# Attention values: the high and low parts of a head stacked as one 128-column stationary

### Which function is being tuned?

```
s = q @ k.T * scale            (+ mask, sink or relative bias)
p = softmax(s)
o = p @ v                      # keys x 64 per head
...
y = concat(o) @ w_out
```

### What does the change do?

The values are stored with the high and low 64 columns of a head side by side. One stationary of 128 columns is then multiplied by the high and by the low transposed probabilities, two matmuls a key block. Rows 0 to 63 of the PSUM output hold the products with the high values, rows 64 to 127 those with the low values, low x low included. When a pair of units is done, ScalarE copies the lower 64 rows of PSUM to SBUF, VectorE adds the upper rows to them in SBUF, ScalarE copies the sum to the high part, and GpSimd subtracts to get the low part.

```diff
     def mixer_buffers(tag, off, nq, tq, nk, tk, nv, wv, order="qkv"):
...
+            if n == "v":
+                pair = at(f"{tag}_v", [nv, wv // HD, 2, HD], off, F32R)
+                out["vhi"], out["vlo"] = (pair[:, :, :, z, :] for z in range(2))
...
-    def head_out(i, n=1):
-        return ps[0:HD, 6 + i // 2 % 2, i % 2 * P:(i % 2 + n) * P]
+    def head_out(i, rows=slice(0, P), n=1):
+        return ps[rows, 6 + i // 2 % 2, i % 2 * P:(i % 2 + n) * P]
+
+    def sum_place(a, j):
+        return a["sums"][HALF_ROWS[a["units"][2 * j][1][1]], j % 2, :]
+
+    def v_pair(a, i, b):
+        c, x = a["units"][i]
+        return a["v"][:, x[4][b], a["vhead"](c, x)].rearrange("p z c -> p (z c)")
...
         def values(i):
...
-                pe.wait_ge(a["s_m_lo"], pairs_done(a, i // 2 - 1))
+                pe.wait_ge(a["s_sum"], pairs_done(a, i // 2 - 1))
...
-                    for j, (z, p) in enumerate(((0, 0), (0, 1), (1, 0))):
-                        mm = nc.tensor.matmul(head_out(i), a["v"][z][:, blocks[b], a["vcol"](c, x)],
-                                              a["pt"][p][:, i % 2, b * P:(b + 1) * P], start=b == 0 and j == 0,
-                                              stop=b == len(blocks) - 1 and j == 2)
+                    for p in range(2):
+                        mm = nc.tensor.matmul(head_out(i), v_pair(a, i, b), a["pt"][p][:, i % 2, b * P:(b + 1) * P], start=b == 0 and p == 0,
+                                              stop=b == len(blocks) - 1 and p == 1)
...
+        def out_part(j):
+            act.wait_ge(a["s_pv"], a["u0"] + 2 * j + 2)
+            if j >= 2:
+                act.wait_ge(a["s_m_lo"], pairs_done(a, j - 1))
+            nc.scalar.activation(sum_place(a, j), head_out(2 * j, HALF_ROWS[1], 2), ACT.Copy).then_inc(a["s_part"], 1)
+
         def out(j):
-            act.wait_ge(a["s_pv"], a["u0"] + 2 * j + 2)
-            nc.scalar.activation(out_place(a, j, 0), head_out(2 * j, 2), ACT.Copy).then_inc(a["s_o"], 1)
+            act.wait_ge(a["s_sum"], pairs_done(a, j + 1))
+            nc.scalar.activation(out_place(a, j, 0), sum_place(a, j), ACT.Copy).then_inc(a["s_o"], 1)
...
             if i >= 2 and i % 2 == 0:
-                out(i // 2 - 1)
+                out_part(i // 2 - 1)
+            if i >= 3 and i % 2 == 1:
+                out((i - 3) // 2)
...
-        def out_low(j):
-            dve.wait_ge(a["s_o"], pairs_done(a, j + 1))
-            nc.vector.tensor_tensor(out_place(a, j, 1), head_out(2 * j, 2), out_place(a, j, 0).bitcast(F32), ALU.subtract
-                                    ).then_inc(a["s_m_lo"], 1)
+        def out_sum(j):
+            dve.wait_ge(a["s_part"], pairs_done(a, j + 1))
+            nc.vector.tensor_tensor(sum_place(a, j), head_out(2 * j, HALF_ROWS[0], 2), sum_place(a, j), ALU.add
+                                    ).then_inc(a["s_sum"], 1)
...
     def att_pool(pool, a, beside=None):
...
+        def out_low(j, divided):
+            other_rows = a["units"][2 * j][1][1] == 1
+            if other_rows:
+                pool.wait_ge(a["s_norm"], a["u0"] + divided)
+            pool.wait_ge(a["s_o"], pairs_done(a, j + 1))
+            nc.gpsimd.tensor_tensor(out_place(a, j, 1), sum_place(a, j), out_place(a, j, 0).bitcast(F32), ALU.subtract
+                                    ).then_inc(a["s_m_lo"], 1)
+            if other_rows:
+                pool.wait_ge(a["s_m_lo"], pairs_done(a, j + 1))
+
         for i in range(1, a["n"]):
             att_divide(pool, a, i)
+            if i >= 5 and i % 2 == 1:
+                out_low((i - 5) // 2, i + 1)
             if beside:
                 beside(i)
+        for j in range(a["n"] // 2 - 2, a["n"] // 2):
+            out_low(j, a["n"])
```

More of the change, by code:

```diff
@@ L236, in write_program, with by_head @@
     wide_pt, narrow_pt = turned_buffers("wide", T), turned_buffers("narrow", S)
+    def by_head(v):
+        return v.rearrange("p t h c -> p (t h) c")
     def mixer_buffers(tag, off, nq, tq, nk, tk, nv, wv, order="qkv"):
@@ L242, in mixer_buffers @@
         for n in order:
+            if n == "v":
+                pair = at(f"{tag}_v", [nv, wv // HD, 2, HD], off, F32R)
+                out["vhi"], out["vlo"] = (pair[:, :, :, z, :] for z in range(2))
+                off += 8 * nv * wv
+                continue
             for part in ("hi", "lo"):
@@ L245, in mixer_buffers @@
                 off += 4 * int(np.prod(cols[n]))
-        return [out[n + part] for n in "qkv" for part in ("hi", "lo")], off
-    l0_qkv, _off = mixer_buffers("l0", Y, 4, T, 1, T, 6, P)
+        return [out[n + part] for n in "qkv" for part in ("hi", "lo")], pair, off
+    l0_qkv, l0_v, _off = mixer_buffers("l0", Y, 4, T, 1, T, 6, P)
     d_f = at("d_f", [4, T], _off)
@@ L252, in write_program @@
     assert _off + 16 * T == H
-    l1_qkv, _off = mixer_buffers("l1", XC, 8, S, 2, T, 6, 2 * P, "kvq")
+    l1_qkv, l1_v, _off = mixer_buffers("l1", XC, 8, S, 2, T, 6, 2 * P, "kvq")
     assert _off <= H
+    att_sums = [at(f"{tag}_att_sums", [2, 2 * P], off) for tag, off in (("l0", SCR + 12288), ("late", SCR + 7168))]
     l1_qs = [at(f"l1_qs{j}", [2, S], MODRAW + 8 * S * j, F32R) for j in range(2)]
     s_qs = [at(f"s_qs{j}", [2, S], MODRAW + 8 * BLK + 8 * S * j, F32R) for j in range(2)]
-    s_qkv, _off = mixer_buffers("s", XC, 4, S, 4, S, 4, 4 * P)
+    s_qkv, s_v, _off = mixer_buffers("s", XC, 4, S, 4, S, 4, 4 * P)
     rel = at("rel", [8, 2 * P], _off)
@@ L2373, in l0_in_act @@
         act.wait_ge(st["v_t"], 1)
-        nc.scalar.activation(l0_qkv[4][:].rearrange("p t c -> p (t c)"), head_rms, ACT.Copy).then_inc(st["v_hi"], 1)
+        nc.scalar.activation(by_head(l0_qkv[4]), head_rms.rearrange("p (x c) -> p x c", c=HD), ACT.Copy).then_inc(st["v_hi"], 1)
         att_exps(act, l0_att, 1)
@@ L2434, in l0_in_dve @@
         att_row_max(dve, l0_att, 1)
-        v_hi, v_lo = (v[:].rearrange("p t c -> p (t c)") for v in l0_qkv[4:6])
+        v_hi, v_lo = (by_head(v) for v in l0_qkv[4:6])
         dve.wait_ge(st["v_hi"], 1)
-        nc.vector.tensor_tensor(v_lo, head_rms, v_hi.bitcast(F32), ALU.subtract).then_inc(st["v_lo"], 1)
+        nc.vector.tensor_tensor(v_lo, head_rms.rearrange("p (x c) -> p x c", c=HD), v_hi.bitcast(F32), ALU.subtract).then_inc(st["v_lo"], 1)
     def pool_mean(dve, st, n):
@@ L2605, in v_high @@
         def v_high(t):
-            nc.scalar.activation(v[0][:, t:t + 2, :], ps[:, 4 + t // 2, :].rearrange("p (t c) -> p t c", t=2),
+            nc.scalar.activation(by_head(v[0][:, t:t + 2]), ps[:, 4 + t // 2, :].rearrange("p (x c) -> p x c", c=HD),
                                  ACT.Copy).then_inc(st["v_hi"], 1)
@@ L2658, in v_low @@
             dve.wait_ge(st["v_hi"], 1 + t // 2 + 1)
-            nc.vector.tensor_tensor(v[1][:, t:t + 2, :], ps[:, 4 + t // 2, :].rearrange("p (t c) -> p t c", t=2),
-                                    v[0][:, t:t + 2, :].bitcast(F32), ALU.subtract).then_inc(st["v_lo"], 1)
+            nc.vector.tensor_tensor(by_head(v[1][:, t:t + 2]), ps[:, 4 + t // 2, :].rearrange("p (x c) -> p x c", c=HD),
+                                    by_head(v[0][:, t:t + 2]).bitcast(F32), ALU.subtract).then_inc(st["v_lo"], 1)
         for p in range(9):
@@ L2732, in last_q_act, with attention @@
             nc.scalar.activation(l1_qkv[0][:, 7, :], qraw[:, 0:S], ACT.Copy).then_inc(st["hi"], 1)
-    def attention(name, units, q, k, v, out, qchunk, kchunk, vcol, outchunk, next_block, ready, qs, pt, free, after=None, extra=None, sink=None, flip=0, held=1):
+    def attention(name, units, q, k, v, sums, out, qchunk, kchunk, vhead, outchunk, next_block, ready, qs, pt, free, after=None, extra=None, sink=None, flip=0, held=1):
         whole = [(c, x) for c in range(ATT_ITERS) for x in units]
@@ L2750, in attention @@
             cum.append(cum[-1] + len(g))
-        return dict(name=name, units=whole, q=q, k=k, v=v, out=out, qchunk=qchunk, kchunk=kchunk, vcol=vcol,
+        return dict(name=name, units=whole, q=q, k=k, v=v, sums=sums, out=out, qchunk=qchunk, kchunk=kchunk, vhead=vhead,
                     outchunk=outchunk, ready=ready, qs=qs, pt=pt, free=free, flip=flip, held=held, extra=extra, sink=sink, groups=groups, cum=cum, n=len(whole), next=next_block,
@@ L2755, in attention @@
                     **{"s_" + s: sem(f"att_{s}") for s in (
-                        "qk", "negm", "p", "rinv", "norm", "t", "hi", "lo", "pv", "o", "m_lo")})
+                        "qk", "negm", "p", "rinv", "norm", "t", "hi", "lo", "pv", "part", "sum", "o", "m_lo")})
     ATT_ITERS = 4
@@ L2818, in values @@
         def values(i):
-            c, x = a["units"][i]
+            blocks = a["units"][i][1][4]
             if i >= 4 and i % 2 == 0:
-                pe.wait_ge(a["s_m_lo"], pairs_done(a, i // 2 - 1))
-            blocks = x[4]
+                pe.wait_ge(a["s_sum"], pairs_done(a, i // 2 - 1))
             for g, (b0, b1) in enumerate(a["groups"][i]):
@@ L2867, in att_act @@
```

(23 more changed lines are left out.)

### What did one profiled run look like?

How to read it: one execution, slowest core, us unless ns; L and a number is a source line. 1 busy time by engine, 2 the same in 40 slices (tenths; PEclk the granted TensorE clock), 3 DMA queues, 4 the chain that set the end, 5 groups by cost and what they waited for, 6 DMA issues and landing times.

```text
span 2765.1 us, 44995 instructions
## 1 busy us (share of the span) xinstructions
PE 2681.4 (97%) x17456; PEld 2397.3 (87%) x17456; DVE 1774.0 (64%) x2919; ACT 1229.6 (44%) x2261; POOL 1577.5 (57%) x994
## 2 busy tenths in 40 slices
PE   8989999999999999999999999999989999999998
PEld 6778888788999899988999889999877788989997
DVE  6788766677776678567777667776553522455554
ACT  3267332223445357543444334443464833434443
POOL 1333554444566443357999479996433344478784
PEclk8999999999999999999999999999999999999999
DMA  6323555443576422223555225553323222123232
GB/s 248 104 47 105 201 210 190 145 145 114 191 258 221 146 65 60 85 99 138 174 172 181 99 99 183 173 190 112 121 55 108 84 99 99 53 93 114 93 101 68
DMA packets 103919, 362.42 MB, mean 131 GB/s; under 512 B 12449, under 2 KB 14625, under 8 KB 102305
## 3 DMA queue, kind: packets, MB, share of 16 engines
q1 hardware_dynamic: 103714, 359.63, 38.6%
HBM read 338.61 MB, written 2.10 MB: 123 GB/s over the span
## 4 chain that ended last, share of the span: by engine, by line
PE 83%; DVE 10%; ACT 3%; issue 2%; POOL 1%; DMA 1%; POOLq 0%; SPq 0%; ACTq 0%; DVEq 0%
PE ps L354 52%; PE ps L1301 17%; PE ps L2827 3%; PE ps L2815 2%; PE ps L2797 2%; PE ps L778 1%; DVE negm L2876 1%; PE ps L3020 1%; PE ps L598 1%; DVE dump L414 1%; PE ps L2582 1%; PE ps L2800 1%; POOL w_lo L331 1%; ACT w_hi L325 1%; ACT prob L2849 1%
## 5 line engine op out<-in xcount | busy, mean ns | idle before, releaser
L331 POOL TENSOR_TENSOR w_lo<-raw,w_hi 128x1024 fp32r<-128x1024 f32 x277 | 702.1, 2541 | 708.1 <-ACT w_hi L325 614.6
L325 ACT ACTIVATE w_hi<-raw 128x1024 fp32r<-128x1024 f32 x285 | 297.9, 1055 | 492.7 <-PE ps L354 434.5
L354 PE MATMUL ps<-h_hi,w_hi 128*128 128x512 f32 (+1 forms) x1096 | 363.3, 346 | 11.3 <-DVE h_lo L647 6.6
L1183 POOL TENSOR_TENSOR w_lo<-raw,w_hi 128x512 fp32r<-128x512 f32 x234 | 341.2, 1475 | 52.1 <-ACT w_hi L1167 52.1
L354 PE MATMUL ps<-h_hi,w_lo 128*128 128x512 f32 (+1 forms) x1096 | 356.7, 340 | 0.0
L354 PE MATMUL ps<-h_lo,w_hi 128*128 128x512 f32 (+1 forms) x1096 | 356.6, 340 | 0.0
L354 PE MATMUL ps<-n_hi,w_hi 128*128 128x512 f32 (+1 forms) x976 | 340.2, 349 | 10.5 <-DVE n_lo L905 9.5
L354 PE MATMUL ps<-n_lo,w_hi 128*128 128x512 f32 (+1 forms) x976 | 328.5, 337 | 0.0
L354 PE MATMUL ps<-n_hi,w_lo 128*128 128x512 f32 (+1 forms) x976 | 328.5, 337 | 0.0
L354 PE MATMUL ps<-ffn_hi,w_hi 128*128 128x512 f32 (+1 forms) x868 | 312.3, 360 | 12.2 <-DVE y L1907 9.0
L354 PE MATMUL ps<-ffn_lo,w_hi 128*128 128x512 f32 (+1 forms) x868 | 310.7, 358 | 0.0
(11 more groups left out here) (395 smaller groups left out, 6993.8 us busy)
## 6 DMA issues: line engine op xcount, KB each, us to landing
raw<-w_stream SPq DMA_DIRECT2D x441, 512.0 KB, 3.3
modraw<-mod_stream SPq DMA_DIRECT2D x102, 512.0 KB, 4.5
mod_extra<-mod_stream SPq DMA_DIRECT2D x74, 512.0 KB, 4.6
mod_pair<-mod_first SPq DMA_DIRECT2D x7, 1024.0 KB, 13.9
l_qs<-l_q_hi SPq DMA_DIRECT2D x32, 128.0 KB, 2.3
l_qs<-l_q_lo SPq DMA_DIRECT2D x32, 128.0 KB, 2.4
l_qs<-l_q_hi SPq DMA_DIRECT2D x16, 192.0 KB, 2.9
l_qs<-l_q_lo SPq DMA_DIRECT2D x16, 192.0 KB, 3.5
```

The source lines that it names most:

```text
L325: nc.scalar.activation(w_hi[:, c % RING, :], raw[:, c % RING, :], ACT.Copy).then_inc(hi_ready, 1)
L331: nc.gpsimd.tensor_tensor(w_lo[:, c % RING, :], raw[:, c % RING, :], w_hi[:, c % RING, :].bitcast(F32), ALU.subtract).then_inc(lo_ready, 1)
L354: mm = nc.tensor.matmul(out, w[a], x[b][:, off:off + n], start=first and i == 0, stop=last and i == 2)
L1183: ins = nc.gpsimd.tensor_tensor(lo, item_raw(c, k), hi.bitcast(F32), ALU.subtract)
```

### How long did it take before?

| | |
|---|---|
| median of 3 runs | 2770.68 us (2765.91 to 2774.3) |
| span of the profiled execution | 2765.1 us |
| TensorE busy, whole span | 97% (weight loads 87%) |
| VectorE, ScalarE, GpSimd busy | 64%, 44%, 57% |
| share of the chain that ended last on TensorE | 83% |
| of it on the values line (L2827) | 3% |
| ScalarE copy of a pair's output, 64 x 256 | 373 ns |
| VectorE low part of a pair's output, 64 x 256 | 412 ns |

### What did the forecast say?

TensorE was taken to set the pace in the attention stages. Wide products adding 24 to 30 us, less perhaps 4 to 6 us of idle time, plus longer stage ends, made about 24 us: 2795 us, between 2781 and 2806.

### Faster or slower?

The edit cost 1.2% of the run time.

The changed kernel is slower: 1.0125 times the kernel before (95% interval 1.011 to 1.0139), which is 2804 us against 2769.4 us (1.0125 x 2769.4), 35 us more. Single executions spread far more than before: 2790.96 to 2810.12 us in those that are compared, with a mean granted TensorE clock between 0.982 and 0.990 (1.00 is 2.4 GHz), where the kernel before has 0.989 to 0.993 in 13 executions. Three of the ten executions of the change took 2922 to 2933 us at a mean clock of 0.94 and are left out of the comparison.

What follows compares the result with a forecast made beforehand.

Steps and rivals of the forecast that it cites:

- The direction: Whole kernel: slower by over 0.3%, chance 0.89, because two 128-column products hold TensorE longer than three 64-column ones.
- The other outcome that the prediction named: Value products: wide loads hidden, starts every 0.06 us, 35 us saved, about 2735 us; chance of over 0.3% faster 0.05.
- that term: Attention value products on TensorE: 0.04 to 0.05 us more a key block, 24 to 30 us over 592 blocks.
- idle time: TensorE's idle 8 us in the first attention stage and 4 in the second, absorbing perhaps 4 to 6 us.
- the even distance: Value products: every wide one starts 0.11 to 0.115 us after the one before, every old one after 0.06 us.
- The end of a stage: Last pair of each attention stage: four steps where it passed through two, put at about 1 us each.

### Why was the prediction right, and what it left out?

**The direction was right, for the reason given.** The forecast was that two products with a 128-column stationary take longer than three with 64 columns, because two scores matmuls of the new shape stood 0.11 us apart in the trace of before and the old products 0.06 us. In the changed kernel the new products do start 0.11 us apart. With the three narrow products put back and all the rest of the change kept, the kernel took 2775.18 us, 6 us over the kernel before; with the wide products alone in the kernel before, and nothing else of the change, it took 2791.79 us in its best execution. So the main cause of the slowdown from 2769 to 2804 us is the wide stationary: about half of the 35 us is the slower pace of its products, and about half a lower TensorE clock that lasts longer with them. That the columns that move or come out do not set the distance is shown by doubling the moving columns to 256: the products then start 0.12 us apart. That the loading of the stationary does is borne out by two matmuls of the new shape in the trace of before, behind four with 256 moving columns:

```profile
1041.30 0.22 PE L2800 MATMUL ps<-mask,ident_r 128*128 128x128 f32 x1
1041.30 0.19 PEld L2800 LDWEIGHTS ps<-ident_r,mask 128*128 128x128 f32 x1
1041.36 0.27 PE L2800 MATMUL ps<-ident_r,mask 128*128 128x128 f32 x1
1041.41 0.30 PEld L2803 LDWEIGHTS ps<-loaded,ones 128*128 128x128 f32 x2
```

The first of them is followed by the second after only 0.06 us, while the loads start 0.11 us apart here too. The other outcome that the prediction named, loads hidden behind the matmul before them and 35 us saved, did not come: a matmul that is followed after 0.06 us does not cover loads that start 0.11 us apart.

The Trainium skill, in TensorE: Matmul & The Clock Gate, section LDWEIGHTS, gives the load of P columns as P / 1.2 ns, which is an estimate of 107 ns for 128 columns and 53 for 64. The trace agrees with it at the upper clock, with 0.11 and 0.06 us, though the 0.06 could as well be the time of the 128 moving columns. The same page of the Trainium skill, section Back-to-back issue gap, states about 81 ns a matmul for a stream of loads and matmuls with 128 moving columns. The trace does not agree: with a load of 128 columns for each it is 0.11 us, and that decides.

**The size of that term was too large.** The prediction put 0.04 to 0.05 us a key block and 24 to 30 us in all, and gave 4 to 6 us of it to idle time. At a granted clock of 1.00 the second attention stage got through 203 key blocks in 100 us before, and through 189 to 192 after, by the counts of products and of transposes. Before, in a stretch of the second stage:

```profile
L2827 PE MATMUL ps<-wide_pt_hi,l_v_hi 128*64 128x128 f32 x203 | 42.1, 240 | 0.0
```

and after:

```profile
L2842 PE MATMUL ps<-wide_pt_hi,l_v 128*128 128x128 f32 x189 | 45.7, 283 | 0.0
...
L2831 PE MATMUL ps<-loaded,prob 128*128 128x128 f32 x192 | 29.4, 280 | 0.0
```

That is 0.493 us a block before and about 0.525 after (some matmul records are missing from a trace), so 0.03 us more. The step that failed is the even distance: the first product after the transposes is followed by the second only 0.14 us later, before as after, so one product of each unit had nothing to lose. Before:

```profile
1042.05 0.30 PE L2827 MATMUL ps<-wide_pt_hi,l_v_hi 128*64 128x128 f32 x1
...
1042.19 0.23 PE L2827 MATMUL ps<-wide_pt_lo,l_v_hi 128*64 128x128 f32 x1
```

After, two such products start at 1100.48 and 1100.62 us. For 4.5 blocks a unit, 8 x 0.11 - 12.5 x 0.06 = 0.13 us, or 0.03 a block. Times 592 that is 18 us. Idle time took a part of it, as forecast: with the wide products alone in the kernel before, the three attention stages got 4.4, 6 (without what the clock took) and 1.4 us longer, 12 in all, so some 6 of the 18 us went into waits.

**The end of a stage was nearly right.** I had put about 1 us a stage for the last pair's four steps. Before, ScalarE and VectorE, then the next matmul:

```profile
1138.76 0.38 ACT L2856 ACTIVATE n_hi<-ps 64x256 fp32r<-64x256 f32 x1 [1.21 <-PE ps L2827]
1139.17 0.42 DVE L2894 TENSOR_TENSOR n_lo<-ps,n_hi 64x256 fp32r<-64x256 f32 x1 [1.10 <-ACT n_hi L2856]
...
1139.64 0.50 PE L354 MATMUL ps<-n_hi,w_hi 128*128 128x512 f32 x1 [0.92 <-DVE n_lo L2894]
```

After:

```profile
1165.39 0.38 ACT L2872 ACTIVATE late_att_sums<-ps 64x256 f32<-64x256 f32 x1 [1.07 <-PE ps L2842]
1165.80 0.42 DVE L2917 TENSOR_TENSOR late_att_sums<-ps,late_att_sums 64x256 f32<-64x256 f32 x1 [1.41 <-ACT late_att_sums L2872]
1166.25 0.41 ACT L2876 ACTIVATE n_hi<-late_att_sums 64x256 fp32r<-64x256 f32 x1 [0.48 <-DVE late_att_sums L2917]
1166.83 0.72 POOL L2962 TENSOR_TENSOR n_lo<-late_att_sums,n_hi 64x256 fp32r<-64x256 f32 x1 [1.65 <-ACT n_hi L2876]
...
1167.61 0.51 PE L363 MATMUL ps<-n_hi,w_hi 128*128 128x512 f32 x1 [2.26 <-POOL n_lo L2962]
```

TensorE's wait there went from 0.92 to 2.26 us, 1.34 us more, in the second stage and in the third. In the first stage it is hidden: from the last transposes there to the first of the second stage it is 730.3 us before and 729.1 after, because other work of TensorE stands directly behind that attention.

**The clock was not in the prediction, and made up for the rest.** The profile gives the TensorE clock that was granted, 1.00 for 2.4 GHz and 0.50 for 1.2. At the start of the second stage TensorE waits, 1.8 us in one piece, before as after, in the kernel with narrow products and the long chain too. In the changed kernel the granted clock then fell to half and stayed there for about 35 us in the execution shown, which cost 17 us. The size of that part differs from one execution to the next, and this is most of the spread. An estimate from the mean clocks: the kernel before has 0.9915 on average, so an execution of 2809.05 us at 0.982 lost (0.9915 - 0.982) x 2807 = 27 us by the clock and some 13 us otherwise; the seven executions of the changed kernel that are compared lose 4 to 27 us by the clock and 13 to 20 us, 16 on average, otherwise. (The clock is given to 0.001, which is 3 us.) By the same estimate the wide products alone cost 13 us otherwise, and the narrow products with the long chain 1 to 2 us. So about half of the 35 us is the slower pace of the products and the chain, and about half the clock; the forecast of 2795 us, which had only the first half and had it too large by some 8 us, came near the 2804 us partly by luck: four of the seven executions compared took longer than 2806 us, the end of the forecast's range.

That the long stay at the lower clock comes from the wide products is shown by the two kernels that change only them: with 64-column stationaries (10 executions) the mean clock was 0.988 to 0.991, with 256 moving columns (4 executions) 0.990 to 0.991, while the wide products with 128 moving columns had 0.982 to 0.986 in 6 of 9 executions under 2815 us, the longer chain present or not. In the second stage of the traces, the clock was back within 4 us of its fall with either of the first two, and after some 20 us (wide products alone) and 35 us (the change) with the wide products. Why it comes back so late with them stays open, and so does why it falls in one execution and not in another after the same wait: in the profiled execution of the kernel before it stayed at 1.00.

The Trainium skill, in TensorE: Matmul & The Clock Gate, Part 1, says that the lower clock is the default and that activity lifts it. The trace neither bears that out nor refutes it by its busy times: at a granted clock of 0.50 TensorE's records were busy 10.00 of 10.00 us, matmuls and weight loads alike, as they were at 1.00, so the busy share of a profile does not tell which level holds.

### What carries over to other kernels?

Before merging narrow stationaries into a wide one, look in the trace for two matmuls in a row that have the new shape of stationary and as few moving columns, and compare the distance of their starts: with 128 moving columns the 128-column stationary cost 0.11 us here against 0.06, so two were dearer than three. With 256 moving columns the same load cost 0.12 us; a wide stationary needs that much behind it. And where a stage begins after a wait, look at the granted clock of the stretches behind it, not at the busy share.

### What did the runs show of the hardware that was not expected?

TensorE ran at 1.2 GHz for some 35 us while its records show it busy without a gap; at that clock it got through 50 instructions in 10 us in place of 91. Doubling the columns that each of the wide products moves cost 0.01 us a product and went with a clock that, in the traced execution, was back at 2.4 GHz within 4 us of its fall.
